# Samples' weighted values: values standing, four probability columns moving

## The chip, the cores and the metric

One core of a Trainium2 chip runs the whole kernel. The metric is device time in microseconds (us) of one execution. All times below are in us unless marked ns.

## The reference, cut to what matters

The program is one step of a decoder layer: an input projection, a pooling branch, an attention branch that attends to selected keys only, an output projection with the residual, and a final RMSNorm. It is done for one prompt of 1040 tokens and for 8 samples of one new token each, which have 1024 past keys in a paged cache. The change touches the attention of the 8 samples, and there only the last product, the sum of the values weighted by the probabilities:

```python
s = jnp.where(valid[:, :, None, None, :], s, -jnp.inf)
p = jax.nn.softmax(s, axis=-1).astype(v_sel.dtype)
o = jnp.einsum('btgrk,btkgd->btgrd', p, v_sel)      # g: 2 key/value heads, r: 4 heads each, d: 128
```

For a sample there are 8 heads in 2 groups of 4; the 4 heads of a group share the values of one key/value head. There are 1025 keys (8 pages of 128, and the sample's own new key). Keys that were not selected have a probability of 0, so all 1025 are summed. The result is multiplied by a gate, silu(z_attn), and goes into the output projection.

## The kernel before, in words

The kernel is written by hand for five engines, each with its own order of work, joined by semaphores. TensorE (PE) goes through these stages: input projection; indexer; top-k scores; pool branch; prompt attention; sample attention; output projection in 32 units of 128 output channels (line 1859), each followed by turns (line 1842) and, on VectorE (DVE), the residual and the norm.

The sample attention runs after the prompt attention. For 16 pairs of a sample and a key/value head, PE turns the keys (line 1781), ScalarE (ACT) copies them to SBUF, and PE multiplies them with the queries (lines 1792 and 1794). DVE and ACT make the softmax of all 64 rows (8 samples by 8 heads) at once in `sprob`. PE turns `sprob` (lines 1798 and 1799), and ACT copies the result into `spt`: 128 keys on the partitions, for each of 8 pages and the new key 64 columns, 8 for a sample.

Then comes the stage that is changed. A loop over the 8 samples holds `spt`'s 8 columns of a sample as the standing operand (the one loaded into the array) and streams 256 value columns (2 key/value heads by 128 channels) past it: 8 pages at line 1821, and the new value, one row of `vnew`, at line 1823. All calls of a sample sum into one stretch of PSUM of 8 partitions (heads) by 256 columns. This computes each head's sum with both key/value heads; only half of it is used. After every second sample, ACT copies 8 x 512 out of PSUM (line 1074, `sout`, which lies in `skt`), and PE turns it in four pieces (line 1808) into bank 6, so that channels stand on the partitions. The turns of a pair of samples are queued behind the next sample's matmuls; those of the last pair stand at the end. DVE multiplies bank 6 with the gate into `osamp` in two instructions (line 1431) and increments `sgated`.

Three waits follow the last turn, on the semaphore `so_turned`:

- ACT, before `operand_hi(k)` for k = 4 to 15 (line 1046), which rounds one of 16 blocks of the output projection's input, read from `orow`, to its high part. The space that these write to is still read by the value matmuls until then. DVE makes the low part behind it (`operand_lo`, line 1410), and PE's unit 0 waits for it block by block (`o_lo`).
- DVE, before the gate.
- SyncE (SP) waits for `sgated` before it stores `osamp` (line 769); behind that in its queue are the loads of `orow` for k = 8 to 15 (line 775), the rows of the prompt that the residual needs (line 763), and the weights of units 2 and on (line 309).

SP and GpSimd (POOL) load the cached values before the stage, at line 483. Blocks 0 to 3 of the output projection's input are ready before the stage ends.

Another place of the kernel is used for comparison. At line 1647 (pool branch), `strow`, 120 rows by 128 columns in f32, is the standing operand and 8 columns of a constant move; 8 calls, one accumulation each.

Of the kernel before, what the change touches and what calls it, by code (L numbers as in the profile page):

```python
# [16 lines left out]
ALU = mybir.AluOpType  # L17
ACT = mybir.ActivationFunctionType
# [4 lines left out]
META, SEQ, NSAMP = 16, 1024, 8  # L23
# [5 lines left out]
HEADS, KVH, HD = 8, 2, 128  # L29
IH, ID = 16, 64  # L30
PAST, PAGE, NPAGES = 1024, 128, 8
# [17 lines left out]
BANK = 512  # L49
# [58 lines left out]
def build(nc, io):  # L108
# [19 lines left out]
    with ExitStack() as top:  # L128
# [7 lines left out]
        ps = top.enter_context(nc.psum_tensor("ps", [128, 8, BANK], F32))  # L136
        psf = ps[:, :, :].rearrange("p b c -> p (b c)")
        cst = sb("cst", [128, K_S])
        ident = cst[:, K_ID:K_ID + 128]
# [6 lines left out]
        with ExitStack() as c1:  # L146
# [12 lines left out]
            with ExitStack() as c2:  # L159
                slot67 = sb("slot67", [128, 2, NPAGES, KVH * HD], F32, c2)  # L160
                vslot3 = sb("vslot3", [128, NPAGES, KVH * HD], F32, c2)
                skt = sb("skt", [128, 2, PAST], F32, c2)
# [3 lines left out]
                spt = sb("spt", [128, NPAGES + 1, 64], F32, c2)  # L166
# [56 lines left out]
        with ExitStack() as c1:  # L223
# [6 lines left out]
            zsamp = sb("zsamp", [128, HEADS, NSAMP], F32, c1)  # L230
            ast = sb("ast", [128, 3, NPROB, 4], F32, c1)
            sst64 = sb("sst64", [64, 3], F32, c1)
            osamp = sb("osamp", [128, HEADS, NSAMP], F32, c1)
# [3 lines left out]
            with ExitStack() as c2:  # L237
                vnew = sb("vnew", [1, NSAMP * KVH * HD], F32, c2)
# [12 lines left out]
        S = {}  # L251
        for name in ("cst_in", "g_in", "x_in0", "x_in1", "x_in2", "x_sq", "x_rms", "x_sqrt", "x_scaled", "x_scaled_rest",
                     "x_turned", "a_hi", "a_lo", "w_in0", "w_in1", "w_in2", "w_in3", "w_hi", "w_lo", "w_used",
                     "evac", "stored0", "stored1", "small", "pages_in", "state_in", "ul_in", "ul_turned", "ul_kept", "ul_out", "st_summed", "st_kept", "psg_kept",
                     "p_in", "p_mixed", "p_mm", "p_scaled", "p_gated", "p_stored", "pool_step",
                     "spos_in", "kin_in", "vin_in", "aq_in0", "aq_in1", "az_in0", "az_in1",
                     "kvtok_kept0", "kvtok_kept1", "kv_out", "kv_turned", "gated", "o_stored0", "o_stored1",
                     "pv_mm", "vnew_in", "sv_used", "so_copied", "so_turned", "ck_in0", "ck_in1", "cv_in0", "cv_in1", "cv0_in4",
                     "cv0_in5", "cv0_in6", "cv0_in7", "cv1_in4", "cv1_in5", "cv1_in6", "cv1_in7",
                     "sgated", "os_stored", "o_in0", "o_in1", "o_in2", "o_in3", "o_hi", "o_lo",  # L260
                     "xb_in0", "xb_in1", "h_added", "h_turned", "squared", "fx_in",
                     "fg_in", "hg_made", "f_scale", "f_act", "f_rms", "f_sqrt", "f_done", "y_out0", "y_out1",
                     "ak_hi", "ak_lo", "knew_kept", "aqk", "aq_hi", "aq_lo", "p_turned", "pt_copied", "amax", "aexp",
                     "abias", "normed0", "normed1", "inverse", "dist_made", "dist_masked", "sk_turned", "sk_copied", "sqk", "smax", "sexp",
                     "sp_turned", "spt_copied", "qz_made", "sdist", "sbias_made", "snormed",
                     "kiw_turned", "kiw_kept", "kiraw_in", "ki_hi", "ki_lo", "q_in", "q_hi", "q_lo", 
                     "logits", "relu_done", "scored", "score_init",
                     "ik0_in0", "ik0_in1", "ik1_in0", "ik1_in1", "ik_turned", "ik_copied", "qb_ready", "slogits", "srelu", "ssum", "ssum_kept",
                     "wcol_in", "ikn_in", "maxed", "taken", "outs"):
            S[name] = sem(name)  # L270
# [205 lines left out]
        def value_slot(b):  # L476
            return vslot[:, b, :, :] if b < 3 else vslot3[:, :, :] if b == 3 else late_slot(b)
# [77 lines left out]

            return 0 if k % 2 == 0 else 1536 - (w - 2 * BANK if w > 2 * BANK else 0)

        SAMPLE_BANKS = (0, 1, 2, 5)
        sout = skt[0:HEADS, :, :].rearrange("p a (j c) -> p (a j) c", c=BANK)  # L560

        def sample_out(b):
            return ps[0:HEADS, SAMPLE_BANKS[b // 2], 256 * (b % 2):256 * (b % 2) + 256]

        def out_bank(u):
            return 7 if u % 2 == 0 else 2
# [251 lines left out]
        def _(act):  # L818
# [56 lines left out]
            for what, *x in indexer_order():  # L875
# [5 lines left out]
                n, k = divmod(u, IH // 2)  # L881
# [6 lines left out]
                o = logit_column(u, w)  # L888
                nc.scalar.activation(relu_of(u)[0:rows, 0:w], psf[0:rows, o:o + w], ACT.Relu).then_inc(S["relu_done"], 1)  # L889

            for what, *x in samples_order():
                if what == "step":
                    step_act(act, *x)
                if what == "turn":
                    j = x[0]
# [64 lines left out]
            for q in range(4):  # L960
# [6 lines left out]
                if q == 0:  # L967
                    g = groups - 1
# [8 lines left out]
            for x in range(6):  # L977
                m, c = divmod(x, 3)
# [33 lines left out]
            for k in range(NHEAD + LAG):  # L1012
# [14 lines left out]
                if 1 <= k <= NHEAD:  # L1027
# [3 lines left out]
                    x = prob[0:n, u % NPROB, r, 0:w]  # L1031
                    h = 4 * AUNITS[u][1] + r
# [3 lines left out]
                if k % 2 and 3 <= k < NHEAD + 2:  # L1036
# [3 lines left out]
                    x = prob[0:n, u % NPROB, r, 0:w]  # L1040
# [8 lines left out]
            for m in range(NSAMP * KVH):  # L1049
                b, g = divmod(m, KVH)  # L1050
# [18 lines left out]
            act.wait_ge(S["sp_turned"], 1)  # L1069
            nc.scalar.activation(spt[:, 0:NPAGES, :], ps[:, 3, :].rearrange("p (j r) -> p j r", r=64), ACT.Copy)  # L1070
            nc.scalar.activation(spt[0:1, NPAGES, :], ps[0:1, 4, 0:64], ACT.Copy).then_inc(S["spt_copied"], 1)
            for j in range(NSAMP // 2):
                act.wait_ge(S["sv_used"], 2 * j + 2)
                nc.scalar.activation(sout[:, j, :], ps[0:HEADS, SAMPLE_BANKS[j], :], ACT.Copy).then_inc(S["so_copied"], 1)

            act.wait_ge(S["so_turned"], NSAMP // 2)
            for k in range(4, KT):
                operand_hi(k)

# [65 lines left out]
            x = final_rows(t)[:, 0:3, :]  # L1145
# [7 lines left out]
        def _(dve):  # L1153
# [20 lines left out]
            for i in range(NTILE):  # L1174
# [13 lines left out]
                x = xt[0:n, i % 3, 0:DSPLIT]  # L1188
# [12 lines left out]
            c = cols_of(NTILE - 1)  # L1201
# [28 lines left out]
            for what, *x in indexer_order():  # L1230
# [4 lines left out]
                i, h, k = IUNITS[u]  # L1235
# [7 lines left out]
                out = score_of(i)[0:rows, :]  # L1243
# [6 lines left out]
            for b in range(NSAMP):  # L1250
                r = 64 * (b % 2)
                for h in range(2):
                    last = nc.vector.tensor_copy(qbd[r:r + 64, b // 2, 16 * b + 8 * h:16 * b + 8 * h + 8],
                                                 qlast[r:r + 64, h, :, b])
# [62 lines left out]
            for t in TOPK_TILES:  # L1317
                n = 128 if t < NTILE - 1 else 40
                x = score_of(t)[0:n, :]
# [53 lines left out]
            for k in range(NHEAD):  # L1373
                u, r = divmod(k, 4)
                i, g = AUNITS[u]
# [4 lines left out]
                x = prob[0:n, u % NPROB, r, 0:w]  # L1380
                o = score_bank(k, w)
# [18 lines left out]
            for m in range(NSAMP * KVH):  # L1400
                b, g = divmod(m, KVH)
                x = nc.vector.tensor_copy(qz[:, m, 8 * b + 4 * g:8 * b + 4 * g + 4], qsamp[:, 4 * g:4 * g + 4, b])
# [21 lines left out]
            nc.vector.tensor_scalar(sprob[:, :], sprob[:, :], sst64[:, 2:3], None, ALU.mult).then_inc(S["snormed"], 1)  # L1424
            for s in range(2):
                split_lo(dve, B_OUT, s)
            dve.wait_ge(S["so_turned"], NSAMP // 2)
            for g in range(KVH):
                heads = slice(4 * g, 4 * g + 4)
                turned = ps[:, 6, 0:KVH * HEADS * NSAMP].rearrange("p (b x) -> p b x", b=NSAMP)  # L1430
                last = nc.vector.tensor_tensor(osamp[:, heads, :].rearrange("p h b -> p b h"),
                                               turned[:, :, HEADS * g + 4 * g:HEADS * g + 4 * g + 4],
                                               zsamp[:, heads, :].rearrange("p h b -> p b h"), ALU.mult)
            last.then_inc(S["sgated"], 1)

            for k in range(4, KT):
# [57 lines left out]
            for u in range(UNITS):  # L1494
# [11 lines left out]
                if NOUT + 3 <= u < NOUT + 15:  # L1506
                    t, half = divmod(u - NOUT - 3, 2)
                    last = scale(t, 2 * half, 2 * half + 2)
# [12 lines left out]
        def _(pe):  # L1521
            pe.wait_ge(S["cst_in"], 16)
            for i in range(NTILE):
                pe.wait_ge(S["x_scaled"], i + 1)
                n = cols_of(i)
                for q in range(4):
# [4 lines left out]
                    for k in range(4):  # L1531
                        last = nc.tensor.transpose(ps[:, TBANKS[q], 128 * k:128 * k + n],
                                                   xt[0:n, i % 3, 128 * (4 * q + k):128 * (4 * q + k) + 128],
                                                   ident[0:n, 0:n])
# [16 lines left out]
            for n in (0, 1):  # L1551
                for a in range(KT):
                    last = step(n, a, WIDTH0 if n == 0 else 128, chunks=[2 - n])
# [4 lines left out]
            for i in range(NTILE):  # L1558
                n = cols_of(i)
                at = 3072 + 80 * i if i < 6 else 3584 + 80 * (i - 6)  # L1560
                last = nc.tensor.transpose(psf[0:n, at:at + WIDTH0], stage[0:WIDTH0, 1, 128 * i:128 * i + n],
                                           ident[0:WIDTH0, 0:WIDTH0])
# [6 lines left out]
            for what, *x in indexer_order():  # L1569
# [5 lines left out]
                n, k = divmod(u, IH // 2)  # L1575
# [8 lines left out]
                o = logit_column(u, w)  # L1584
# [14 lines left out]
            for what, *x in samples_order():  # L1599
                if what == "step":  # L1600
                    step_among(pe, *x)
                if what == "turn":
                    j = x[0]
# [41 lines left out]
            for c in range(POOLW // 128):  # L1645
                g = c // 2
# [153 lines left out]
            pe.wait_ge(S["spt_copied"], 1)  # L1800
            pe.wait_ge(S["vnew_in"], 16)

            def turn_samples(j):

                pe.wait_ge(S["so_copied"], j + 1)
                for x in range(2 * KVH):
                    o = HEADS * (2 * KVH * j + x)
                    last = nc.tensor.transpose(ps[:, 6, o:o + HEADS], sout[:, j, 128 * x:128 * x + 128],
                                               ident[0:HEADS, 0:HEADS])
                last.then_inc(S["so_turned"], 1)  # L1810

            for b in range(NSAMP):
                for half in range(2):
                    if b == 0:
                        pe.wait_ge(S[f"cv_in{half}"], 16 * 4 * NPAGES // 2)
                    if b >= 4:
                        pe.wait_ge(S[f"cv{half}_in{b}"], 16 * NPAGES // 2)

                o = HEADS * b
                for k in range(NPAGES):  # L1820
                    nc.tensor.matmul(sample_out(b), spt[:, k, o:o + HEADS],  # L1821
                                     value_slot(b)[:, k, :], start=k == 0, stop=False)
                nc.tensor.matmul(sample_out(b), spt[0:1, NPAGES, o:o + HEADS], vnew[0:1, 256 * b:256 * b + 256],
                                 start=False, stop=True).then_inc(S["sv_used"], 1)
                if b >= 2 and b % 2 == 0:
                    turn_samples(b // 2 - 1)
            turn_samples(NSAMP // 2 - 1)

            def turn_h(u):  # L1830

# [148 lines left out]
```

## Time and profile before

| | us |
|---|---|
| time, median of 3 runs | 1909.57 (1908.47 to 1912.28) |
| the profiled execution's own time | 1913.45 |
| its span in the trace | 1911.8 |
| PE busy with matmuls | 1810.8 (95%) |
| DVE busy | 977.9 (51%) |
| ACT busy | 594.1 (31%) |

### The profile page before, as it was taken

Reading aid. Unit: us, or ns where it says so; the run is one execution under the profiler, and the core shown is the slowest. Engines: PE = TensorE matmul, PEld = TensorE weight load, DVE = VectorE, ACT = ScalarE, POOL = GpSimd, SP = SyncE. Lnnn points to the kernel's source line nnn. Section 1 sums busy time; section 2 is a strip of 40 time slices with the busy share of each in tenths; the row PEclk is TensorE's granted clock in tenths of the full one; section 3 lists DMA queues with packets and bytes.
Section 4 is the critical chain, followed back from the end, with each engine's and each line's share of the span. In section 5 each row is a group of like instructions: output and inputs, shape, how many; then the busy total and the mean of one; then the engine's idle time right before and its main releaser. Section 6 shows DMA issues by size and latency. Waiting matters only on the chain.

```text
span 1911.8 us, 26779 instructions
## 1 busy us (share of the span) xinstructions
PE 1810.8 (95%) x10630; PEld 1645.3 (86%) x10630; DVE 977.9 (51%) x1579; ACT 594.1 (31%) x880; POOL 236.3 (12%) x236
## 2 busy tenths in 40 slices
PE   5999999998999999999999999899988899999996
PEld 4899889977999999999999999566554599999996
DVE  7511277767876665656565656654532321212365
ACT  6311255551111211111111111666643312212343
POOL 5200000012000003031332510200022000000020
PEclk8999999999999989999999999999999999999998
DMA  7132332213322223232324231523357452122485
GB/s 237 48 106 91 83 88 68 58 54 83 98 80 67 66 69 116 68 128 72 124 67 140 68 112 45 158 64 100 94 169 230 157 155 67 56 67 66 134 243 191
DMA packets 252273, 200.04 MB, mean 105 GB/s; under 512 B 24912, under 2 KB 233416, under 8 KB 249479
## 3 DMA queue, kind: packets, MB, share of 16 engines
q1 hardware_dynamic: 236273, 146.07, 26.9%
q10 hardware_dynamic: 10590, 38.79, 5.4%
q0 software_dynamic: 5312, 13.83, 2.2%
q8 instruction: 67, 1.10, 0.2%
q14 instruction: 31, 0.25, 0.0%
HBM read 156.20 MB, written 42.90 MB: 104 GB/s over the span
## 4 chain that ended last, share of the span: by engine, by line
PE 84%; DVE 6%; ACT 4%; DMA 2%; issue 2%; SPq 2%; POOL 0%; ACTq 0%; DVEq 0%; POOLq 0%
PE ps L365 48%; PE ps L1859 18%; PE ps L1595 4%; PE ps L1732 4%; PE ps L1718 2%; PE ps L1792 2%; PE ps L1821 2%; ACT pts L1021 1%; PE ps L1752 1%; PE ps L1667 1%; PE ps L1842 1%; PE ps L1781 1%; DVE wlo L335 1%; DMA orow<-mix_scratch 1%; DVE alo L1169 1%
## 5 line engine op out<-in xcount | busy, mean ns | idle before, releaser
L335 DVE TENSOR_TENSOR wlo<-wraw,whi 128x1024 fp32r<-128x1024 f32 x152 | 195.5, 1287 | 633.8 <-ACT whi L326 633.5
L365 PE MATMUL ps<-ahi,whi 128*128 128x344 f32 (+3 forms) x1984 | 443.8, 327 | 5.9 <-ACT stage L526 3.2
L365 PE MATMUL ps<-ahi,wlo 128*128 128x344 f32 (+3 forms) x1984 | 439.1, 325 | 0.0
L365 PE MATMUL ps<-alo,whi 128*128 128x344 f32 (+3 forms) x1984 | 437.9, 324 | 0.0
L365 PEld LDWEIGHTS ps<-ahi,whi 128*128 128x128 f32 x1984 | 339.8, 190 | 11.4 <-ACT stage L526 4.5
L365 PEld LDWEIGHTS ps<-alo,whi 128*128 128x128 f32 x1984 | 340.4, 189 | 0.0
L365 PEld LDWEIGHTS ps<-ahi,wlo 128*128 128x128 f32 x1984 | 339.4, 189 | 0.0
L1859 PE MATMUL ps<-oparts,whi 128*128 128x376 f32 (+1 forms) x1536 | 322.9, 324 | 6.5 <-DVE oparts L1410 6.5
L326 ACT ACTIVATE whi<-wraw 128x1024 fp32r<-128x1024 f32 x152 | 160.8, 1059 | 471.3 <-PE ps L365 313.8
L1859 PEld LDWEIGHTS ps<-oparts,whi 128*128 128x128 f32 x1536 | 261.3, 190 | 8.7 <-DVE oparts L1410 8.3
L1859 PE MATMUL ps<-oparts,wlo 128*128 128x376 f32 (+1 forms) x768 | 205.0, 321 | 0.0
L1272 DVE MATCH_REPLACE8 score<-m,score 128x384 f32<-128x384 f32 (+6 forms) x224 | 204.3, 925 | 0.0
L1262 DVE MAX8 m<-score 128x8 f32<-128x384 f32 (+6 forms) x224 | 192.0, 927 | 0.4 <-DVE score L1272 0.2
L1859 PEld LDWEIGHTS ps<-oparts,wlo 128*128 128x128 f32 x768 | 141.6, 190 | 0.0
L1732 PE MATMUL ps<-pts,kvtok 128*128 128x512 f32 (+1 forms) x180 | 85.9, 559 | 15.2 <-ACT pts L1021 14.9
L521 ACT ACTIVATE stage<-ps 128x1032 f32<-128x1032 f32 x24 | 24.8, 1033 | 214.6 <-PE ps L365 214.5
L1383 DVE CUSTOM_DVE_ANT_0 prob<-score,ps 16x1040 f32<-16x1040 f32 (+6 forms) x56 | 52.4, 935 | 70.5 <-PE ps L1718 70.3
L1244 DVE SCALAR_TENSOR_TENSOR score<-wraw,wsc,score 128x384 f32<-128x384 f32 (+6 forms) x56 | 57.2, 1022 | 23.5 <-ACT wraw L889 21.5
L1595 PE MATMUL ps<-khi,qst 128*128 128x512 f32 (+3 forms) x208 | 60.6, 355 | 7.4 <-ACT wraw L889 4.8
L1244 DVE SCALAR_TENSOR_TENSOR score<-relub,wsc,score 128x384 f32<-128x384 f32 (+6 forms) x56 | 56.0, 1000 | 22.0 <-ACT relub L889 18.9
L1954 POOL TENSOR_TENSOR late<-late 128x512 f32<-128x512 f32 (+1 forms) x9 | 14.3, 1618 | 405.6 <-ACT ps L1101 405.6
L1021 ACT ACTIVATE pts<-ps 128x512 f32<-128x512 f32 (+2 forms) x90 | 44.3, 519 | 56.2 <-PE ps L1752 55.6
(199 smaller groups left out, 1680.3 us busy)
## 6 DMA issues: line engine op xcount, KB each, us to landing
wraw<-w_in SPq DMA_DIRECT2D x88, 512.0 KB, 3.8
wraw<-w_out SPq DMA_DIRECT2D x64, 512.0 KB, 4.2
proj_scratch<-stage ACTq DMA_DIRECT2D x36, 524.0 KB, 2.7
orow<-mix_scratch SPq DMA_DIRECT2D x16, 524.0 KB, 7.1
xt<-x_prompt SPq DMA_DIRECT2D x7, 1024.0 KB, 5.7
qraw<-proj_scratch SPq DMA_DIRECT2D x24, 256.0 KB, 4.4
fh<-x_prompt SPq DMA_DIRECT2D x5, 1024.0 KB, 9.2
y_prompt<-fh ACTq DMA_DIRECT2D x5, 1024.0 KB, 4.8
```

What stands on the lines that cost most here:

```text
L326: nc.scalar.activation(hi[:, s, :, 0:width], wraw[:, 2 * p + s, :, 0:width], ACT.Copy).then_inc(S["w_hi"], 1)
L335: nc.vector.tensor_tensor(lo[:, s, :, 0:width], wraw[:, 2 * p + s, :, 0:width], hi[:, s, :, 0:width].bitcast(F32), ALU.subtract).then_inc( ...
L365: last = nc.tensor.matmul(ps[0:width, 3 * pair(n) + c, 0:tn], w[:, s, k, 0:width], m[:, a, t0:t0 + tn], start=(a == 0 and w is hi and m is ...
L1021: nc.scalar.activation(pts[0:kn, t % 2, 0:w], ps[0:kn, 5 + t % 2, 0:w], ACT.Copy).then_inc(S["pt_copied"], 1)
L1244: nc.vector.scalar_tensor_tensor(out=out, in0=relu_of(u)[0:rows, 0:keys_of(i)], scalar=wsc[0:rows, i, 8 * h + k:8 * h + k + 1], in1=out, o ...
L1262: x = nc.vector.max(m8[0:r, m, :], score_of(t)[0:r, :])
L1272: x = nc.vector.match_replace(score_of(t)[0:r, :], m8[0:r, m, :], score_of(t)[0:r, :], NEG_TAKEN)
L1383: nc.vector.tensor_tensor_reduce(x, dist_of(i)[0:n, :], psf[0:n, o:o + w], 1.0, NEG_TAKEN, ALU.add, ALU.max, peak).then_inc(S["abias"], 1)
L1595: last = nc.tensor.matmul(psf[0:rows, o + c:o + c + cw], qst[:, n % 2, k, 0:rows], m[:, c:c + cw], start=m is khi, stop=m is klo)
L1718: last = nc.tensor.matmul(psf[0:n, o + c:o + c + cw], q[:, qbuf(u), 4 * g + r, 0:n], m[:, g, c:c + cw], start=m is akh and q is qh, stop=q ...
L1732: nc.tensor.matmul(ps[:, out_bank(v), 0:4 * n], kvtok[0:kn, j, 256 + 128 * g:256 + 128 * g + 128], pts[0:kn, t % 2, 0:4 * n], start=j == 0 ...
L1859: last = nc.tensor.matmul(ps[:, 3 * pair(n) + c, 0:tn], w[:, s, k, :], oparts[:, a, x, t0:t0 + tn], start=a == 0 and w is whi and x == 0, ...
```

## The change

The two operands of the weighted values change places. For each sample and each key/value head, the values (128 keys by 128 channels) are now the standing operand and the 4 probability columns of the group's heads move; 8 pages and the new value sum into 4 columns of bank 6, 128 channels on the partitions. So the sums come out in the layout that the gate wants. ACT's four copies, PE's sixteen turns and the semaphores `so_copied` and `so_turned` go; ACT and DVE wait for `sv_used`, which PE increments after a sample's last matmul; DVE's gate is one instruction. Samples, pages and the waits for loads keep their order.

```diff
             act.wait_ge(S["sp_turned"], 1)
...
-            for j in range(NSAMP // 2):
-                act.wait_ge(S["sv_used"], 2 * j + 2)
-                nc.scalar.activation(sout[:, j, :], ps[0:HEADS, SAMPLE_BANKS[j], :], ACT.Copy).then_inc(S["so_copied"], 1)
-
-            act.wait_ge(S["so_turned"], NSAMP // 2)
+            act.wait_ge(S["sv_used"], NSAMP)
             for k in range(4, KT):
                 operand_hi(k)
...
-            dve.wait_ge(S["so_turned"], NSAMP // 2)
-            for g in range(KVH):
-                heads = slice(4 * g, 4 * g + 4)
-                turned = ps[:, 6, 0:KVH * HEADS * NSAMP].rearrange("p (b x) -> p b x", b=NSAMP)
-                last = nc.vector.tensor_tensor(osamp[:, heads, :].rearrange("p h b -> p b h"),
-                                               turned[:, :, HEADS * g + 4 * g:HEADS * g + 4 * g + 4],
-                                               zsamp[:, heads, :].rearrange("p h b -> p b h"), ALU.mult)
+            dve.wait_ge(S["sv_used"], NSAMP)
+            last = nc.vector.tensor_tensor(osamp[:, :, :].rearrange("p h b -> p b h"),
+                                           ps[:, 6, 0:HEADS * NSAMP].rearrange("p (b h) -> p b h", b=NSAMP),
+                                           zsamp[:, :, :].rearrange("p h b -> p b h"), ALU.mult)
             last.then_inc(S["sgated"], 1)
...
-                o = HEADS * b
-                for k in range(NPAGES):
-                    nc.tensor.matmul(sample_out(b), spt[:, k, o:o + HEADS],
-                                     value_slot(b)[:, k, :], start=k == 0, stop=False)
-                nc.tensor.matmul(sample_out(b), spt[0:1, NPAGES, o:o + HEADS], vnew[0:1, 256 * b:256 * b + 256],
-                                 start=False, stop=True).then_inc(S["sv_used"], 1)
-                if b >= 2 and b % 2 == 0:
-                    turn_samples(b // 2 - 1)
-            turn_samples(NSAMP // 2 - 1)
-
+                for g in range(KVH):
+                    o = HEADS * b + 4 * g
+                    out, d = ps[:, 6, o:o + 4], slice(128 * g, 128 * g + 128)
+                    for k in range(NPAGES):
+                        nc.tensor.matmul(out, value_slot(b)[:, k, d], spt[:, k, o:o + 4], start=k == 0, stop=False)
+                    last = nc.tensor.matmul(out, vnew[0:1, 256 * b + 128 * g:256 * b + 128 * g + 128],
+                                            spt[0:1, NPAGES, o:o + 4], start=False, stop=True)
+                last.then_inc(S["sv_used"], 1)
```

The function `turn_samples`, which is removed, waited for `so_copied` and turned four pieces of 8 x 128 of `sout` into bank 6.

## Rows read from the trace of the kernel before

**Rows 1.** The chain that ended last, 1466 to 1540: start, length, what.

```profile
1466.89 5.13 PE ps L1821 x16
...
1502.12 0.60 ACT skt L1074
...
1502.76 0.42 PE ps L1808 x4
...
1503.20 1.09 ACT oparts L1046
...
1504.31 3.58 DVE oparts L1410 x3
...
1507.91 6.02 DMA orow<-mix_scratch
...
1527.29 12.44 PE ps L1859 x60
```

**Rows 2.** Groups of instructions by line and form, 1466 to 1504.

```profile
L1821 PE MATMUL ps<-vslot,spt 128*8 128x256 f32 x64 | 16.0, 408 | 0.8 <-ACT spt L1071 0.8
L1823 PE MATMUL ps<-vnew,spt 1*8 1x256 f32 x16 | 4.7, 376 | 0.0
L1431 DVE TENSOR_TENSOR osamp<-ps,zsamp 128x32 f32<-128x32 f32 x2 | 0.3, 216 | 36.0 <-PE ps L1808 36.0
```

**Rows 3.** Timeline around line 1647: start, length, engine, line, instruction [idle before].

```profile
706.10 3.48 PEld L1647 LDWEIGHTS ps<-cst,strow 120*128 120x128 f32 x16 [3.24 <-issue]
706.13 3.55 PE L1647 MATMUL ps<-cst,strow 120*128 120x8 f32 x16 [2.99 <-ACT ulrow L916]
...
709.46 0.83 PEld L365 LDWEIGHTS ps<-ahi,whi 128*128 128x128 f32 x3
...
709.72 0.22 ACT L918 ACTIVATE sst<-ps 128x64 f32<-128x64 f32 x1 [3.73 <-PE ps L1647]
```

**Rows 4.** Stretches: length, busy time (instructions) of PE, PEld, DVE, ACT, POOL; PEclk.

```profile
706.10:709.50 3.40, 3.37 (x16) 3.40 (x17) 3.40 (x6) 0.00 (x0) 0.00 (x0) 0.50 0.57 153
709.50:715.60 6.10, 6.10 (x22) 6.10 (x23) 2.74 (x3) 0.22 (x1) 0.00 (x0) 0.50 0.10 19
715.60:718.00 2.40, 2.40 (x17) 2.40 (x16) 0.00 (x0) 0.00 (x0) 0.00 (x0) 0.99 0.00 0
1459.90:1463.20 3.30, 0.00 (x0) 0.00 (x0) 2.52 (x3) 0.67 (x1) 0.74 (x2) 0.99 1.09 347
1463.20:1466.90 3.70, 1.23 (x10) 0.95 (x11) 2.96 (x4) 3.25 (x6) 0.23 (x1) 0.50 1.05 395
1466.90:1470.00 3.10, 3.10 (x8) 1.05 (x9) 0.30 (x1) 0.00 (x0) 0.00 (x0) 0.50 0.95 366
1470.00:1503.10 33.10, 32.42 (x155) 12.15 (x152) 0.00 (x0) 2.35 (x4) 0.00 (x0) 1.00 0.01 2
```

**Rows 5.** Timeline in prompt attention: f32 weight loads of 128 columns, full clock.

```profile
1397.63 0.30 PEld L1732 LDWEIGHTS ps<-pts,kvtok 128*128 128x128 f32 x2 [0.54 <-ACT pts L1021]
...
1398.60 0.19 PEld L1718 LDWEIGHTS ps<-akl,qh 128*128 128x128 f32 x1 [0.24 <-issue]
1398.71 0.19 PEld L1718 LDWEIGHTS ps<-akh,ql 128*128 128x128 f32 x1
```

**Rows 6.** Timeline: two matmuls in succession that sum into the same column.

```profile
1416.49 0.23 PE L1794 MATMUL ps<-knew,qz 128*64 128x1 f32 x2
```

**Rows 7.** Waits, 1440 to 1560: total, times, longest.

```profile
PE ps L1859 <- DVE oparts L1410: 6.5, 5, 2.9
```

**Rows 8.** Weight loads of unit 0, first at full clock and then at half.

```profile
1505.09 0.70 PEld L1859 LDWEIGHTS ps<-oparts,whi 128*128 128x128 f32 x4
1505.77 0.36 PEld L1859 LDWEIGHTS ps<-oparts,wlo 128*128 128x128 f32 x2
...
1523.90 1.27 PEld L1859 LDWEIGHTS ps<-oparts,whi 128*128 128x128 f32 x4
1525.16 0.64 PEld L1859 LDWEIGHTS ps<-oparts,wlo 128*128 128x128 f32 x2
```

More of the change, by code:

```diff
@@ L257, in build @@
                      "kvtok_kept0", "kvtok_kept1", "kv_out", "kv_turned", "gated", "o_stored0", "o_stored1",
-                     "pv_mm", "vnew_in", "sv_used", "so_copied", "so_turned", "ck_in0", "ck_in1", "cv_in0", "cv_in1", "cv0_in4",
+                     "pv_mm", "vnew_in", "sv_used", "ck_in0", "ck_in1", "cv_in0", "cv_in1", "cv0_in4",
                      "cv0_in5", "cv0_in6", "cv0_in7", "cv1_in4", "cv1_in5", "cv1_in6", "cv1_in7",
@@ L556, in score_bank @@
             return 0 if k % 2 == 0 else 1536 - (w - 2 * BANK if w > 2 * BANK else 0)
[L559 to L563, printed above, removed]
         def out_bank(u):
@@ L1801, in _ @@
             pe.wait_ge(S["vnew_in"], 16)
[L1803 to L1810, printed above, removed]
             for b in range(NSAMP):
```

## The prediction

> **What bounds the kernel now.** I read first the chain that ended last, to see whether the changed stage lies on it at all. It does, from end to end [rows 1]: PE starts on the first sample at 1466.89 and the chain stays on PE, with one visit to ACT for the last copy and back to PE for the last turns, until ACT is released at 1503.20. That is 36.3 us in which nothing else decides. Every us that the stage gains or loses moves the start of what follows: ACT's and DVE's blocks of the output projection's input, DMA for the later blocks, and PE again from 1527.29 on.
>
> Next come the groups of the stage [rows 2]. There the reader is to see how a call is counted: samples 0 to 3 have 32 calls at line 1821, and the row has 64. So an f32 matmul call shows as two pairs of a weight load and a matmul. The duration of one, 376 to 408 ns, is that of a single pipelined matmul and not its price; the price is the distance from start to start.
>
> Then I looked for the form that the change brings (128 standing f32 columns, a handful moving) elsewhere in the trace, and found it at line 1647: 120 rows by 128 columns standing, 8 moving [rows 3]. Last, the granted clock in stretches around both places [rows 4], because the same pair costs differently at its two levels. PE stands idle for the softmax, the clock falls at about 1463.2, and the changed stage starts at half clock; in the kernel before, it is back at full after 3.1 us.
>
> **What is removed.** On the path: 144 pairs with 256 moving columns, 16 turns, and the last copy with its way there and back, together 1503.20 - 1466.89 = 36.31 us [rows 1]. Three of ACT's four copies lay beside PE's matmuls and cost nothing. DVE's second gate instruction is 0.2 us of an idle engine [rows 2]; it shortens only the way to the store of `osamp`, and I count it as nothing (at most -0.2).
>
> **What is added.** 8 samples x 2 groups x 9 calls = 144 calls, by [rows 2] 288 pairs. The price of a pair, from the nearest row: the 16 pairs of line 1647 take from 706.10 to 709.46, when the next weights start to load, 3.36 / 16 = 0.210 us [rows 3]. PE was at half clock all that time [rows 4]. The matmuls have almost nothing to stream there, so the weight load sets the distance, and with 4 columns in place of 8 it would still. From the last start to the release of the engine behind it is 709.72 - 709.46 = 0.26 us.
>
> Bounds of that price: from above, the whole of line 1647 up to ACT's start, 3.62 / 16 = 0.226. From below, the loads of 128 columns in prompt attention, at full clock [rows 5]: two of line 1718 start at 1398.60 and 1398.71 and take 0.19 each, and two of f32 at line 1732 are done in 0.30; 0.11 us from start to start either way. Calls with the new value load one row instead of 128; 32 of the 288 pairs. No row shows such a load with 128 columns in f32. Free, they would take 6.7 us off; I give them the full price, since with the value row moving instead, one partition or 128 made next to no difference to the matmul [rows 2].
>
> **Which clock.** This decides the sign, since 288 pairs are 31.7 us at 0.11 and 60.5 us at 0.21. The new stage begins where the old one did, at 1466.89, at half clock. What brought the clock back in the old stage was the matmuls with 256 columns, within 3.1 us [rows 4], and those are gone. Line 1647 shows what the new form does: PE is listed as busy for 3.37 of 3.40 us, weight loads for all of it, and the clock stays at 0.50. Then come projection matmuls with 344 columns, and it takes another 6.1 us of these before the clock is back, about twice the 3.1 us after the softmax [rows 4]. So the 3.4 us of narrow pairs did nothing towards the rise that I can see. A stage made of nothing else should stay at 1.2 GHz until the output projection begins.
>
> **The sum.** 288 x 0.210 + 0.26 = 60.7 us for 36.3 us: +24.4. The release moves from 1503.20 to 1527.6. What is late next: ACT's `operand_hi(4)`, DVE's gate, and behind it SP's queue, with the store of `osamp`, the loads of `orow` for k = 8 to 15, then the residual's rows and the weights of unit 2 on. All hang on the same release, so all move alike, and nothing that PE could do in between is freed: its own queue is in order. I see no cover.
>
> The span goes from 1911.8 to 1936.2 and the profiled execution from 1913.45 to 1937.9. That execution lies 3.9 us above the median of the runs, so on the median I add to 1909.57: 1934.0.
>
> **Half clock carried into unit 0.** After the narrow pairs PE would begin unit 0 at half clock, where before it began at full. A matmul there costs 0.315 us at half (1523.90 to 1525.16, four loads) and 0.17 at full (1505.09 to 1505.77) [rows 8]. If the clock needs 6.1 us of these, as after line 1647, PE loses 6.1 x (1 - 0.17 / 0.315) = 2.8 us; with 3.1 us it loses 1.4. The cover is PE's waits for DVE in unit 0, 6.5 us [rows 7], all after block 8; I count 0. Without that cover it is +1.4 to +2.8.
>
> **The rivals.**
>
> *The clock comes back in the new stage.* If continuous work of any form were enough, then after 3.1 us (15 pairs at 0.21) the other 273 would cost 0.11: 3.1 + 30.0 + 0.26 = 33.4 us, that is 2.9 us less than before, 1906.7. For it speaks that the stage is one unbroken stream of PE work, nine times as long as line 1647's and without waits; against it, line 1647 and the late rise behind it. It decides from the point where 24.4 / 0.10 = 244 of the 288 pairs run at full clock; with fewer the change still loses. The Trainium skill's page "TensorE: Matmul & The Clock Gate" (Part 1, "What's actually happening") says that the throttled state is the default and that activity of PE releases it, by how busy PE was of late. Read with the busy column of the profile this is that rival; the trace does not agree with such a reading, since PE was busy for 3.37 of 3.40 us at line 1647 and got nothing for it. The same page's section "LDWEIGHTS (loading the stationary operand)" gives 107 ns for 128 columns, whatever the number of rows; an estimate by it, 288 x 0.107 = 30.8 us, would make the kernel 5.2 us faster. That agrees with the 0.11 at full clock [rows 5]; the 0.21 of [rows 3] is what a load took at half.
>
> *The clock comes back part of the way through.* Anywhere between the two, some 1908 to 1929. Nothing in the rows speaks for it.
>
> *The cold start of unit 0 is not covered:* 1935.4 to 1936.8. For it speaks that the waits lie late in the unit; against, that they amount to 6.5 us.
>
> *Sums into the same four columns wait for each other.* 18 pairs in succession write the same columns, where line 1647 has two. If its second pairs carried such a wait, with 0.11 for a first and 0.31 for a second, the new stage would take 288 x 0.31 = 89 us: +53, 1963. Against it: two matmuls that sum into the same single column are both done in 0.23 us at line 1794 [rows 6].
>
> **How the numbers follow.** Forecast with the start of unit 0 covered, 0.73; not covered, 0.10; clock back early, 0.10; part of the way, 0.04; sums waiting, 0.03. The likeliest case gives 1934.0. With the price's upper bound, 0.226, the stage is 65.1 + 0.3 us, +29.1, or 1938.7; with part of the new value's pairs cheaper and runs scattering by about 2 us it could be 1930. So 1930 to 1940 holds the first two cases, 0.83. About 0.2% is what a measurement tells from no change, here 3.8 us. The early clock at -2.9 us is mostly within that: same 0.07, faster 0.03, slower 0.90.
>
> **What would show it.** Right: the new value matmuls listed with 128 x 4 and PEclk at 0.50 from 1463 through some 1531; start to start 0.21 us; 288 pairs; ACT's `operand_hi(4)` released near 1527.6, straight from PE; unit 0's last blocks, and the end, later by the same 24 us. Wrong: PEclk back at 1.00 near 1470 and a pair at 0.11 us (the first rival), pairs well over 0.23 us (the last), or the shift shrinking between 1527 and the end, which would mean that the input's loads had slack that I missed.

## The result and the profile after

The changed kernel takes 1939.69 us (median of 4 runs, 1937.9 to 1940.97); the kernel before took 1909.11 in the same comparison. The ratio is 1.0153, 95% interval 1.0139 to 1.0166: slower by 1.5%, about 30 us. That lies in the predicted range, 1930 to 1940, near its upper end and 5.7 us above the likeliest value.

The first lines of the page show more TensorE work. In the row of the granted clock, slices 31 and 32 of 40, 1452 to 1549 us, have fallen to 0.6.

```profile
span 1936.2 us, 27030 instructions
...
PE 1837.6 (95%) x10758; PEld 1695.0 (88%) x10758; DVE 975.4 (50%) x1578; ACT 592.0 (31%) x876; POOL 236.6 (12%) x236
...
PEclk8999999999999989999999999999996699999998
```

In the chain that ended last of the changed kernel (start, length, what) the stage is an even beat of 3.50 us for the 16 pairs of the pages and 0.52 us for the 2 pairs of the new value, 16 times over.

```profile
1465.91 3.58 PE ps L1801 x16
1469.48 0.52 PE ps L1802 x2
1470.00 3.50 PE ps L1801 x16
...
1529.79 0.53 PE ps L1802 x2
...
1530.34 1.09 ACT oparts L1040
...
1555.73 8.49 PE ps L1835 x48
```

These rows answer to [rows 1]. The stage runs from 1465.91 to the release of ACT at 1530.34: 64.4 us where there were 36.3. ACT's block now comes straight from the last matmul; copy and turns are gone, as they should be.

The groups of the stage by line and form, which answer to [rows 2 and 3]:

```profile
L1801 PE MATMUL ps<-spt,vslot 128*128 128x4 f32 x128 | 28.6, 355 | 0.8 <-ACT spt L1065 0.8
L1801 PE MATMUL ps<-spt,slot 128*128 128x4 f32 x128 | 28.6, 355 | 0.0
...
L1801 PEld LDWEIGHTS ps<-spt,vslot 128*128 128x128 f32 x128 | 27.9, 330 | 1.2 <-ACT spt L1065 1.1
...
L1802 PE MATMUL ps<-spt,vnew 1*128 1x4 f32 x32 | 9.4, 360 | 0.0
```

128 + 128 + 32 matmuls make the 288 pairs. Each has 128 columns standing and 4 moving, and the mean load of 330 ns is that of line 1647 in the kernel before (330 ns too), not the 190 ns of a load at full clock [rows 5].

Stretches of the changed kernel (length, busy time and number for PE, PEld, DVE, ACT, POOL; then PEclk), which answer to [rows 4]:

```profile
1462.00:1465.90 3.90, 1.22 (x9) 0.93 (x9) 2.94 (x4) 3.47 (x6) 0.47 (x1) 0.51 0.96 305
...
1470.00:1530.30 60.30, 60.30 (x271) 59.77 (x271) 0.00 (x0) 0.00 (x0) 0.00 (x0) 0.50 0.00 1
1530.30:1533.10 2.80, 2.80 (x9) 2.80 (x10) 1.93 (x3) 2.76 (x3) 0.00 (x0) 0.50 0.17 12
1533.10:1546.00 12.90, 11.91 (x65) 10.96 (x63) 8.08 (x7) 6.06 (x7) 0.00 (x0) 0.97 0.94 340
```

PE is listed as busy for 60.30 of 60.30 us, and the clock stands at 0.50 all the while. It comes back after 2.8 us of unit 0's matmuls.

### The profile page after: what moved, and what is told of

It reads as the page before. It is cut to its first block, busy times and chain, and to the rows that moved or that the text cites. A ratio compares the mean times of both kernels' runs of the same rounds, so it can differ in the third digit from the quotient of the medians.

```text
span 1936.2 us, 27030 instructions
## 1 busy us (share of the span) xinstructions
PE 1837.6 (95%) x10758; PEld 1695.0 (88%) x10758; DVE 975.4 (50%) x1578; ACT 592.0 (31%) x876; POOL 236.6 (12%) x236
## 4 chain that ended last, share of the span: by engine, by line
PE 84%; DVE 6%; ACT 4%; DMA 2%; issue 2%; SPq 1%; ACTq 0%; DVEq 0%
PE ps L365 48%; PE ps L1835 17%; PE ps L1582 4%; PE ps L1719 4%; PE ps L1801 3%; PE ps L1705 2%; PE ps L1779 2%; ACT pts L1015 1%; PE ps L1739 1%; PE ps L1654 1%; PE ps L1818 1%; PE ps L1768 1%; DVE wlo L335 1%; DMA orow<-mix_scratch 1%; DVE alo L1159 1%
```

## The experiments

Times of a run are compared with runs of the kernel before on the same chip, which gave medians of 1910.95 to 1911.82 us.

### Entered at full clock

```diff
+            for _ in range(5):
+                nc.tensor.matmul(ps[:, 7, :], ident, skt[:, 0, 0:BANK], start=True, stop=True)
             pe.wait_ge(S["snormed"], 1)
```

> Five f32 matmul calls of 512 columns (10 instructions, about 0.43 us each at full clock, 4.3 us) stand in PE's idle time of the softmax, so that the narrow stage is entered at full clock; their sums go to a bank that nobody reads. Theory A (a stream of narrow pairs gives no claim to the full clock, however it is entered): the granted clock is 1.00 at the first pairs, a pair costs about 0.11 us there, then the clock falls to 0.50 within a few us and stays there; the stage takes 58 to 63 us in place of 64.4 and the time is 1933 to 1938. Rival B (only the entry at half clock was at fault, and an unbroken stream of PE work would have held the full one): 1.00 to the end, 288 pairs at 0.11, stage about 32 us, time about 1907.

Measured: 1938.9 us, ratio 1.0137 (1.0117 to 1.0157). The stretches show the entry at full clock and the fall:

```profile
1464.00:1468.60 4.60, 3.28 (x15) 1.34 (x13) 3.12 (x6) 3.85 (x6) 0.00 (x0) 1.00 1.06 377
1468.60:1470.80 2.20, 2.14 (x17) 2.12 (x18) 0.82 (x1) 0.01 (x1) 0.00 (x0) 0.91 1.02 404
1470.80:1531.40 60.60, 60.60 (x272) 60.07 (x272) 0.00 (x0) 0.00 (x0) 0.00 (x0) 0.50 0.02 6
```

PE's timeline at the entry (start, length, instruction, idle time before it):

```profile
1467.11 0.71 PE L1787 MATMUL ps<-cst,sprob 64*128 64x64 f32 x8 [0.60 <-DVE sprob L1414]
...
1468.66 1.50 PE L1803 MATMUL ps<-spt,vslot 128*128 128x4 f32 x12 [0.78 <-ACT spt L1065]
```

After some 2 us of narrow pairs the clock falls though PE does not pause in the stage; the other 271 or so took 60.6 us. PE did stand idle for 0.60 and 0.78 us shortly before the entry. The same two pauses stand ahead of the stage in the versions with 120 and 96 columns further down, where the clock did not fall at all, or was back after 3.3 us; so the pauses alone do not keep it low. The entry was not at fault, and rival B fell: the narrow pairs, entered at 1.00, spent 60 us at 0.50. The stage took 62.9 us (1468.66 to 1531.52), 1.6 less than in the changed kernel; the time lies 0.9 us above the range of theory A.

### 64 and 128 moving columns, the same loads

```diff
...
-                        nc.tensor.matmul(out, value_slot(b)[:, k, d], spt[:, k, o:o + 4], start=k == 0, stop=False)
+                        nc.tensor.matmul(out, value_slot(b)[:, k, d], again(spt[:, k, o:o + 4]), start=k == 0, stop=False)
...
```

Here `again` reads the four columns 16 times over (in the second kernel 32 times), and `out` is as wide, with a place of its own for each sample and key/value head. The calls with the new value are widened in the same way, and the gate is two instructions again.

> The same pairs, but the four probability columns move 16 times over, so that 64 columns go past each load (16 equal results, of which the gate reads the first). Number and size of the weight loads are those of the changed kernel. Theory A (the price is that of a 128-column load at the granted clock): no pair gets slower, since 64 columns go by within a load; if the clock stays at 0.50 the stage is again about 64 us and the time 1938 to 1941; if it returns, a pair costs 0.11 and the time is about 1908. Rival C (a pair costs 0.22 us whatever the clock, because of its own overhead): about 1940 at either clock. Rival D (more columns cost more): above 1945.

> As the run with 64 columns, but the four columns move 32 times over, 128 columns a load. Theory A: PE now streams about as long as it loads, the clock comes back after some 3 us as in the old stage, the remaining 270 pairs cost 0.11 us each, the stage takes 33 to 35 us, and the time is 1908 to 1911. Rival C (0.22 us a pair whatever the clock): 1940. If the clock stays at 0.50 in spite of 128 columns, a pair costs 0.22 to 0.23 and the time is 1940 to 1943, and theory A has lost its reason for the low clock.

Measured with 64 columns: 1944.52 us, ratio 1.0167 (1.0147 to 1.0187). The clock stands at 0.50 throughout; the stretch, and then the weight loads of one sample and key/value head on the timeline (start, length):

```profile
1468.80:1536.30 67.50, 67.50 (x289) 63.73 (x289) 0.29 (x1) 0.00 (x0) 0.00 (x0) 0.50 0.08 29
```

```profile
1477.21 3.49 PEld L1808 LDWEIGHTS ps<-spt,vslot 128*128 128x128 f32 x16
1480.82 0.50 PEld L1809 LDWEIGHTS ps<-spt,vnew 1*128 1x128 f32 x2
```

Measured with 128 columns: 1914.46 us, ratio 1.0012 (1.0003 to 1.0022). The stretches of that run, then its chain, then its loads, the last of the sixteen also by itself:

```profile
1466.20:1469.90 3.70, 3.67 (x16) 3.49 (x16) 0.34 (x1) 0.00 (x0) 0.00 (x0) 0.50 0.87 340
1469.90:1506.40 36.50, 36.50 (x274) 32.71 (x273) 0.00 (x0) 0.00 (x0) 0.00 (x0) 1.00 0.01 1
```

```profile
1466.23 3.78 PE ps L1808 x16
...
1506.40 1.09 ACT oparts L1040
```

```profile
1472.77 1.86 PEld L1808 LDWEIGHTS ps<-spt,vslot 128*128 128x128 f32 x16
...
1474.44 0.19 PEld L1808 LDWEIGHTS ps<-spt,vslot 128*128 128x128 f32 x1
1474.75 0.29 PEld L1809 LDWEIGHTS ps<-spt,vnew 1*128 1x128 f32 x2
```

This is the run that shows the cause. Loads, their number and the order are those of the changed kernel; 32 times as many columns move, and the stage is shorter by 24 us (40.2 for 64.4), since the clock is back after 3.7 us and the 16 loads of the pages take 1.86 us, where they take 3.49 in the changed kernel. Rival C, an overhead of 0.22 us at any clock, is out.

Both runs missed their ranges on the high side: 33 to 35 us was expected of the stage with 128 columns, and with 64 no pair was to get slower, yet the stage grew to 67.6 us. The loads tell where it went. Among the pages nothing got slower: with 64 columns the 16 loads take 3.49 us, as with 4, and with 128 they start 0.111 us apart, as I had (the sixteenth at 1474.44, fifteen steps behind 1472.77). What grew is the step from a load of 128 rows to one of one row and back. At half clock it is 0.35 us with 4 moving columns and 0.45 with 64 (the last load of the pages starts at 1480.37, the new value's at 1480.82); at full clock with 128 it is 0.31 (1474.44 to 1474.75), 0.20 above the beat. There are 31 such changes: 31 x 0.10 = 3.1 us is the growth with 64 columns (67.6 for 64.4), and 31 x 0.20 = 6.2 us the miss with 128. So rival D, that more columns cost more, holds at the changes and not among equal loads.

### The sums taken apart

```diff
+                        apart = psf[:, 3584 + 4 * (k + NPAGES * g):3588 + 4 * (k + NPAGES * g)]
-                        nc.tensor.matmul(out, value_slot(b)[:, k, d], spt[:, k, o:o + 4], start=k == 0, stop=False)
+                        nc.tensor.matmul(apart, value_slot(b)[:, k, d], spt[:, k, o:o + 4], start=True, stop=True)
                     last = nc.tensor.matmul(out, vnew[0:1, 256 * b + 128 * g:256 * b + 128 * g + 128],
-                                            spt[0:1, NPAGES, o:o + 4], start=False, stop=True)
+                                            spt[0:1, NPAGES, o:o + 4], start=True, stop=True)
```

> The nine calls of a sample and key/value head write to columns of their own in place of summing into the same four: this leaves out the sum over pages (the gate reads only the new value's share). Theory A: the price of a pair is that of the load, so nothing changes, 0.219 us for a page's pair, stage 64.4, span 1936 to 1939. Rival E (successive sums into the same columns wait): a page's pair falls to 0.21 or below, as at line 1647 where a sum has two pairs, stage 61 us or less.

Measured: one run, 1941.11 us. Its chain has the beat of the changed kernel:

```profile
1473.03 3.50 PE ps L1802 x16
1476.54 0.52 PE ps L1803 x2
```

So sums over the calls into the same four columns do not wait for each other, and the price of the new value's pairs does not come from the sum either. The two pairs of one call still share their columns here; but in the changed kernel the loads of the pages start evenly, 0.213 us apart, with no short and long steps in turn. Rival E, the prediction's last, fell.

### The new values' calls together

```diff
...
+            for b in range(NSAMP):
+                for g in range(KVH):
+                    o, at = HEADS * b + 4 * g, 2048 + 128 * (KVH * b + g)
+                    nc.tensor.matmul(psf[:, at + 124:at + 128], vnew[0:1, 256 * b + 128 * g:256 * b + 128 * g + 128],
+                                     spt[0:1, NPAGES, o:o + 4], start=True, stop=True)
             for b in range(NSAMP):
...
-                    last = nc.tensor.matmul(out, vnew[0:1, 256 * b + 128 * g:256 * b + 128 * g + 128],
-                                            spt[0:1, NPAGES, o:o + 4], start=False, stop=True)
```

> The changed kernel with its 16 calls for the new value taken out of the sums: they run one after the other ahead of the pages, into columns of their own, and DVE adds the two parts (three more small instructions and two waits, about 0.7 us, on the way to the gate). So the switch between loads of 128 rows and of one row comes once in place of 32 times; the number of pairs is the same. Theory A2 (a pair costs 0.2133 us, one load at half clock, and each switch 0.13 us more): stage 288 x 0.2133 + 0.5 = 61.9 us from first load to ACT's release in place of 64.4, time about 2 us less than the changed kernel's, 1937 to 1938 against a kernel before of 1909. Rival F (loads of one row cost 0.26 each wherever they stand): stage 64 us, no gain, and the DVE work comes on top.

Measured: 1935.74 us, ratio 1.0134 (1.0119 to 1.0150). Its chain:

```profile
1466.10 6.99 PE ps L1804 x32
1473.08 54.72 PE ps L1817 x256
...
1527.82 1.09 ACT oparts L1040
```

256 pairs in 54.72 us are 0.2138 each, 32 in 6.99 are 0.2184 with the one change to the pages in it: a load of one row costs what a load of 128 does, when it stands among its like. The Trainium skill says so on the page "TensorE: Matmul & The Clock Gate" (section "LDWEIGHTS (loading the stationary operand)": the columns count, not the rows), and the trace agrees. The stage falls to 61.7 us, where theory A2 had 61.9: the 2.7 us of difference to the changed kernel were the changes between loads of 128 rows and of one, of which one is left. Taking the new value out of the sum has no part in it, since with the sums taken apart the beat stayed. Rival F fell. The time came out 1.3 us below the expected range.

### A version that keeps the clock

Two runs put the findings together: entry at full clock, the pages' columns moved 24 or 30 times over (96 or 120 columns a load), and the new values' calls last, in columns of their own, so that DVE adds two parts ahead of the gate. The third is the kernel before with nothing but the five calls ahead of the stage.

> The kernel before, with five f32 calls of 512 columns in PE's idle time of the softmax. Theory A: the turns of the probabilities and the first sample run at full clock; of the stage's 36.3 us the first 3.1 were at half, so 1.5 to 1.6 go, and 0.4 to 0.5 of the turns: 2 us less than before, a ratio near 0.999. If the sums of the dummy calls run past the end of the softmax, they give back what they outlast (0.43 us each).

> Values standing, the four columns moving 24 times over (96 columns a load), the new values' 16 calls after the pages into columns of their own, entry at full clock by the five calls of 512 columns. Theory A: 96 columns stream in less time than a load takes, so a pair costs what a load costs, 0.11 us at full clock; if the clock is held, 256 x 0.11 + 32 x 0.11 + 0.5 = 32.2 us plus 0.7 us on DVE, 3.4 us less than before, and 0.5 us from the turns: ratio near 0.998. If 96 columns do not hold the clock, it falls within a few us, a pair costs 0.2133 or a little more, and the time is 1935 to 1942. Rival C (0.22 us a pair at any clock) is out by the run with 128 columns.

> As the run with 96 columns, with 120 (the four columns 30 times over). Theory A: the clock is held as with 128 columns, a pair of a page costs 0.117 to 0.124 us since PE now streams as long as it loads; 256 x 0.12 + 32 x 0.11 + 0.5 = 34.7 us plus 0.7 on DVE, and 0.5 less for the turns: 1 to 2 us less than before, ratio 0.999 to 1.000.

| | median us | ratio to before, 95% interval |
|---|---|---|
| before, entered at full clock | 1909.30 | 0.9990 (0.9981 to 0.9999) |
| 96 columns, new values last | 1907.79 | 0.9986 (0.9976 to 0.9995) |
| 120 columns, new values last | 1908.68 | 0.9987 (0.9978 to 0.9996) |

Stretches of the run with 96 columns, then those of the run with 120, its chain, and the chain of the kernel before entered at full clock:

```profile
1464.90:1465.90 1.00, 1.00 (x9) 1.00 (x9) 0.74 (x1) 0.00 (x0) 0.00 (x0) 0.96 0.86 316
1465.90:1469.20 3.30, 3.30 (x17) 3.30 (x17) 0.00 (x0) 0.00 (x0) 0.00 (x0) 0.50 0.96 349
1469.20:1499.00 29.80, 29.80 (x267) 29.69 (x266) 0.00 (x0) 3.64 (x4) 0.00 (x0) 1.00 0.05 20
1499.00:1502.00 3.00, 3.00 (x12) 3.00 (x13) 2.91 (x7) 0.34 (x1) 0.00 (x0) 0.66 0.16 11
```

```profile
1465.90:1494.70 28.80, 28.80 (x257) 28.69 (x257) 0.74 (x1) 0.00 (x0) 0.00 (x0) 1.00 0.12 45
1494.70:1498.40 3.70, 3.70 (x34) 3.68 (x33) 0.00 (x0) 3.65 (x4) 0.00 (x0) 1.00 0.00 0
```

```profile
1465.87 28.84 PE ps L1817 x256
1494.72 3.67 PE ps L1823 x32
```

```profile
1467.85 3.62 PE ps L1823 x16
...
1502.65 1.09 ACT oparts L1046
```

The kernel before, entered at full clock, came out at the ratio that was expected. With 120 columns the clock holds and 256 pairs take 28.84 us, 0.1127 each and not the 0.117 to 0.124 that I expected, since no changes stand among them. This is what the change would be worth at full clock, 32.5 us for all pairs against 34.8 us for the old stage entered at full clock (1467.85 to 1502.65 in that run). But the gain over that simpler kernel, 1908.68 for 1909.30, is within the intervals: both beat the kernel before by 0.1%, and which of them is better these runs do not tell. In the run with 96 columns the clock fell once just after the entry and was back 3.3 us later, with nothing but these pairs running: neither of the two courses that I had expected. It fell a second time 1.0 us after the stage's end, among the wide matmuls of unit 0 and without a pause of PE, behind the 32 narrow pairs of the new value; after the same 32 pairs it did not fall in the run with 120.

### The changed kernel again, and 64 columns entered at full clock

> The changed kernel as it is, in more rounds, to see which part of the difference is the stage. By the profiles the stage grew from 36.3 to 64.4 us, +28.1; the profiled execution of the kernel before spent some 2.5 us more in unit 0 than other runs do, and the time until the stage begins differs by up to 4 us from run to run. Theory A: the medians differ by 28 us within 1.5, a ratio of 1.0139 to 1.0155. If the medians differ by 30 us or more again, the stage leaves 2 us unexplained that come back behind it.

> The run with 64 columns, with the five calls of 512 columns ahead, so that the stage is entered at full clock. It asks whether 64 columns hold what they did not bring back. If they hold it: 1.00 to the end, 256 pairs at 0.12 and 32 at 0.2, stage 37 us, span about 1909. If they do not: the clock falls within a few us, a pair costs 0.225 to 0.23, stage 62 to 66 us, span about 1939 to 1942.

The changed kernel measured 1939.27 us for 1911.08, ratio 1.0150 (1.0133 to 1.0167): +28.2 us, as large as the stage's own growth of 28.1. The first comparison gave 30.6, and its interval (1.0139 to 1.0166, 26.5 to 31.7 us) holds 28.1 too, so nothing has to be explained behind the stage.

64 columns entered at full clock: one run, 1941.37 us.

```profile
1465.30:1466.70 1.40, 0.85 (x7) 0.85 (x8) 1.31 (x2) 0.50 (x2) 0.00 (x0) 0.98 1.01 391
1466.70:1532.70 66.00, 66.00 (x284) 62.23 (x283) 0.00 (x0) 0.00 (x0) 0.00 (x0) 0.50 0.05 19
```

It falls within a us of the entry and stays: in this kernel, 64 columns a load neither brought the clock back nor, behind the same pauses as in the other runs entered at full clock, held it. The stage took 66.9 us, 0.9 above the range for this course.

## Why the prediction was right, and by how much it was off

**Which clock: right, and shown.** The step said that the narrow pairs would leave TensorE at 1.2 GHz until the output projection. It stood at 0.50 for the whole stage, fell to 0.50 when it was entered at 1.00, and rose under the same loads when 128 columns moved. Line 1647 had shown this before the change. The first rival, that continuous PE work of any form is enough, fell with it: read with the busy column, what the Trainium skill says on the page "TensorE: Matmul & The Clock Gate" (Part 1, "What's actually happening") of activity that releases the throttle does not agree with 60.3 us of a fully busy PE at 0.50.

**288 pairs: right. The price: mis-sized.** The term 288 x 0.210 + 0.26 = 60.7 us measured 64.4, 0.224 a pair, inside the upper bound of 0.226. Two things were wrong in it. The weight loads of the changed kernel, on the timeline (start, length), show both:

```profile
1473.95 3.49 PEld L1801 LDWEIGHTS ps<-spt,vslot 128*128 128x128 f32 x16
...
1474.12 0.33 PEld L1801 LDWEIGHTS ps<-spt,vslot 128*128 128x128 f32 x1
1474.33 0.33 PEld L1801 LDWEIGHTS ps<-spt,vslot 128*128 128x128 f32 x1
1474.54 0.33 PEld L1801 LDWEIGHTS ps<-spt,vslot 128*128 128x128 f32 x1
1474.76 0.33 PEld L1801 LDWEIGHTS ps<-spt,vslot 128*128 128x128 f32 x1
...
1477.10 0.33 PEld L1801 LDWEIGHTS ps<-spt,vslot 128*128 128x128 f32 x1
...
1477.45 0.50 PEld L1802 LDWEIGHTS ps<-spt,vnew 1*128 1x128 f32 x2
1477.97 0.50 PEld L1801 LDWEIGHTS ps<-spt,vslot 128*128 128x128 f32 x2
```

The first line is the 16 loads of the pages as one group; the single lines are the second to the fifth and the last of them. Loads in a row start 0.213 us apart (1474.12 to 1474.76, three steps); the mean of 0.210 at line 1647 has a shorter first step in it, as has the first one here, 1473.95 to 1474.12. That is 288 x 0.003 = 0.9 us. And between the last page and the new value it is 0.35 us (1477.10 to 1477.45), 0.14 above the beat. The step behind a change is 0.17, 0.04 below the beat, so that a change costs 0.09 us in all. The step that failed is the one that gave the calls with the new value "the full price": their loads cost that, but each stands alone among loads of 128 rows, and the 31 changes back and forth cost more, 2.9 us by this reading. With the calls put together, which leaves one change, the stage lost 2.7 us, so this share is shown and not only read off. 0.9 + 2.7 is 3.6 of the 3.7 us that the term was short. That the prediction had thought of these calls only as a possible saving is why its likeliest value came out low. Why a change costs time no run here shows.

**What is late next: right.** ACT's `operand_hi(4)` is released straight from PE's last matmul and DVE's gate with it. In the waits of the changed kernel (who, for whom: total, times, longest):

```profile
ACT oparts L1040 <- PE ps L1802: 64.5, 1, 64.5
DVE osamp L1418 <- PE ps L1802: 64.1, 1, 64.1
...
PE ps L1835 <- DVE oparts L1400: 4.3, 3, 2.5
```

**Half clock carried into unit 0: counted as nothing, and nothing it was.** Unit 0 began at half and was at full after 2.8 us; its waits for DVE fell from 6.5 us [rows 7] to 4.3. That they covered it is seen best from the run with 128 columns, whose stage ends at full clock: from the release to unit 1's matmuls it took 25.7 us (1506.40 to 1532.10), the changed kernel 25.4.

**The sum.** +24.4 was predicted, and the two profiled executions do differ by 24.4 (1936.2 for 1911.8). That is chance. The stage grew by 28.1; the changed kernel's execution entered it 1.0 us earlier (1465.91 for 1466.89), and the way from the release to unit 1 was shorter, 25.4 us (1530.34 to 1555.73) for 28.0 in the profiled execution of the kernel before (1503.20 to 1531.22), which ran the last 12 matmuls of unit 0 at half clock, from 1527.29 on [rows 1]. The other runs took 25.5 to 26.3 us for that way, so the 28.0 belongs to that one execution. The medians differ by 30.6 and 28.2, the stage's growth within the measurement. That the time lies 0.3 us inside the upper end of the range is luck too: the growth of 28.1 on the 1909.57 of the prediction is 1937.7.

**The other rivals.** The clock back part of the way: not seen. Sums waiting for each other: refuted by the sums taken apart. The price of 0.11 us a pair, on which the first rival rested, was met wherever the clock stood at 1.00 and equal loads followed each other (0.111 with 128 columns, 0.1127 with 120).

## What to carry to other kernels

Before exchanging standing and moving operands, price the new stream at the clock that it will get, not at the one that the old stream had: look in the same trace for a stretch of the same shape and read the granted clock during it and after it, since a PE listed as busy says nothing of that. Here fewer columns moved for each load made every load twice as dear, and columns that nobody reads, moved along in the time that the load takes anyhow, gave the clock back. And a call of another shape among many equal ones is priced with the change to it and back, so it should stand with its like; a mean over such a mixed row is the price of neither (in the run with 128 columns the chain has 1.98 us for 16 pairs, 0.124 each, where equal loads start 0.111 us apart).

## What the runs showed of the hardware that I had not expected

- At half clock with 4 moving columns, the change between weight loads of 128 rows and of one row makes a step of 0.35 us in place of 0.213, in either order of the two, and the next step is 0.17. With 64 moving columns the step is 0.45, and at full clock with 128 it is 0.31 in place of 0.111. Among themselves loads of one row start 0.213 us apart too.
- Entered at 1.00, behind pauses of 0.60 and 0.78 us, the clock fell within 2 us with 4 moving columns a load and within 1 us with 64, and stood at 0.50 for the 60 us and more that were left; with 96 it fell within 1 us and was back 3.3 us later; with 120 it did not fall. How soon it falls is not explained by the columns alone: 32 pairs with 4 columns, behind no pause, ran 3.7 us at 1.00.
- Among loads of 128 columns that follow each other, the moving columns cost nothing: 16 loads take 3.49 us at half clock with 4 columns and with 64, and at full clock they start 0.111 us apart with 4 columns (entered at full clock, 1468.66 to 1470.10, thirteen steps) and with 128.
